# The chunk ahead of three norms done by halves of its output columns, in a fused two-model transformer kernel

## The diff under test

The last chunk ahead of norms 1, 2 and 3 is done by `gemm_m`, m outermost, so that its first output tile (x tile 6) ends half a chunk earlier. VectorE adds tile 6 to x, and ScalarE squares it, ahead of their splits of a later chunk; tile 7 follows at the end. The squares of tiles 6 and 7 are no longer added by VectorE: TensorE sums the rest and tile 6 at the start of the gap (`tile_sums(k, 6)`), and tile 7 later, with a bank for each 128 tokens. The sums then stand one or two chunks earlier in the gaps of norms 1 and 2, the broadcast one earlier in those of norms 2 and 3. The copy of the rows goes from before h's tile 0 to after it, for norms 2 and 3; the columns after norm 2 go into the next GEMM. `gemm_m` needs both halves of its weights at its start, and frees the first half of them at three quarters of the chunk instead of a half. Other hunks rename semaphores.

```diff
+        SUM_BANK = {1: (0, 1, 4, 5), 2: (0, 1, 4, 5), 3: (4, 5)}
+            def gemm_m(n, hi, lo, cols, at=same, bank=None):
+                start_chunk(n, at)
+                pe.wait_ge(lo_ready, at(n + 1))
...
+                for m in range(2):
+                    for k in range(KT):
+                        o = ps[:, bank + m, 0:cols.stop - cols.start]
...
+                        if m and k == KT // 2 - 1:
+                            last.then_inc(half_used, 1)
+                    last.then_inc((half_done, gemm_done)[m], 1)
 tile_pairs:
+                        if k == 2 and c == 0:
+                            ada_columns(10, ADA_GAP[1])
+            def tile_sums(k, tile):
+                if tile == 6:
+                    pe.wait_ge(sq_used, 3 * k + 3)
+                    pe.wait_ge(sq_tile, k)
+                    parts = (acc2[:, 0], sq[:, 1, 0])
+                else:
+                    pe.wait_ge(sq_done, 4 * k + 4)
+                    parts = (sq[:, 1, 1],)
+                for j, bank in enumerate(SUM_BANK[k]):
+                    for i, part in enumerate(parts):
+                        last = mm(ps[:, bank, 0:1], part[:, j * P:(j + 1) * P], ones[:, 0:1], start=(tile == 6 and i == 0),
+                                  stop=(tile == 7))
+                if tile == 7:
+                    last.then_inc(ss_done, 1)
             def norm_gap(k, group, gap, sums_at, broadcast_at):
+                tile_sums(k, 6)
                 for i in range(ADA_GAP[gap]):
                     if i == sums_at:
-                        norm_sums(k)
+                        tile_sums(k, 7)
...
-                ada_columns(group, ADA_GAP[gap])
+                if k != 2:
+                    ada_columns(group, ADA_GAP[gap])
-                for c in (2, 3):
-                    gemm_f(N_WOUT[l] + c, h_hi, h_lo, width, None, bank=WOUT_BANK[l][c])
+                gemm_f(N_WOUT[l] + 2, h_hi, h_lo, width, None, bank=WOUT_BANK[l][2])
+                gemm_m(N_WOUT[l] + 3, h_hi, h_lo, width, bank=WOUT_BANK[l][3])
-                    norm_gap(1, 5, 0, 3, 5)
+                    norm_gap(1, 5, 0, 2, 5)
-                    norm_gap(3, 11, 2, 2, 4)
+                    norm_gap(3, 11, 2, 1, 3)
+                        elif l == 0 and c == 7:
+                            gemm_m(n, g_hi, g_lo, width, at)
-                    norm_gap(2, 10, 1, 3, 4)
+                    norm_gap(2, 10, 1, 1, 3)
 ScalarE, ahead of split_hi(n + 2, parts=(0,)) in the last chunk:
+            def squares_6(k):
+                w = NORMS[k][3]
+                act.wait_ge(sq_used, 3 * k + 1)
+                act.wait_ge(x_tile, k)
+                A(sq[:, 1, 0, 0:w], x[:, 6, 0:w], ACT.Square).then_inc(sq_tile, 1)
 VectorE:
+                        gated(n, 6, l, 16, bank=WOUT_BANK[l][3], halves=1 + 5 * l, ms=(0,))
+                        split_lo(n + 2, parts=(0,))
+                        gated(n, 6, l, 16, bank=WOUT_BANK[l][3], halves=1 + 5 * l, ms=(1,))
...
-                    if c:
+                    if c in (1, 2):
                         add_squares(2 * l + 1, c)
-                    norm(3, mlp_gain, rows_at=0, rows_done=A_GAP3 + ADA_GAP[2])
+                    norm(3, mlp_gain, rows_at=1, rows_done=A_GAP3 + ADA_GAP[2])
-                    norm(2, mixer_gain, rows_at=0, rows_done=A_GAP3)
+                    norm(2, mixer_gain, rows_at=1, rows_done=A_GAP3)
```

More of the change, by code:

```diff
@@ L277, in build_program @@
         out_ready, stored = sem("out_ready"), sem("stored")
-        last_tile, last_x, xg_done, sums_8 = sem("last_tile"), sem("last_x"), sem("xg_done"), sem("sums_8")
+        xg_done = sem("xg_done")
         eps_set = sem("eps_set")
+        half_done, x_tile, sq_tile = sem("half_done"), sem("x_tile"), sem("sq_tile")
         act_step, dve_step = sem("act_step"), sem("dve_step")
@@ L505, in gemm_f @@
                 last.then_inc(gemm_done, 1)
+            def gemm_m(n, hi, lo, cols, at=same, bank=None):
+                start_chunk(n, at)
+                pe.wait_ge(lo_ready, at(n + 1))
+                s = n % 2
+                bank = 2 * s if bank is None else bank
+                for m in range(2):
+                    for k in range(KT):
+                        o = ps[:, bank + m, 0:cols.stop - cols.start]
+                        wh, wl = w_hi[:, s, k, m * P:(m + 1) * P], w_lo[:, s, k, m * P:(m + 1) * P]
+                        mm(o, wh, hi[:, k, cols], start=(k == 0), stop=False)
+                        mm(o, wh, lo[:, k, cols], start=False, stop=False)
+                        last = mm(o, wl, hi[:, k, cols], start=False, stop=(k == KT - 1))
+                        if m and k == KT // 2 - 1:
+                            last.then_inc(half_used, 1)
+                    last.then_inc((half_done, gemm_done)[m], 1)
             def gemm_f_pair(n, hi, lo, cols, ready, at=same, free=(None, None), early=KT - 2):
@@ L635, in norm_sums @@
                 if k:
-                    pe.wait_ge(sq_last, k)
+                    pe.wait_ge(sq_last, k - 3)
                 parts = (acc2[:, 0], sq[:, 1, 0])[:2 if k else 1]
@@ L1148, in last_chunk @@
                         last = mm(o, wl, g_hi[:, k, 0:SEQ], start=False, stop=(k == KT - 1))
-                    last.then_inc(last_tile, 1)
+                    last.then_inc(half_done, 1)
             def last_norm():
@@ L1155, in last_norm @@
                     if i:
-                        pe.wait_ge(sums_8, i)
+                        pe.wait_ge(sq_tile, 3 + i)
                     for j in range(2):
@@ L1229, in squares @@
                 w = NORMS[k][3]
-                if n is not None:
+                if n is not None and not (j == 3 and 1 <= k <= 3):
                     act.wait_ge(psum_free, n + 1)
-                if j == 3:
+                if j == 3 and not 1 <= k <= 3:
                     act.wait_ge(sq_used, 3 * k + 1)
+                if j == 3 and 1 <= k <= 3:
+                    act.wait_ge(psum_free, n + 1)
+                    A(sq[:, 1, 1, 0:w], x[:, 7, 0:w], ACT.Square).then_inc(sq_done, 1)
+                    return
                 dst = acc2[:, :, 0:w] if j == 0 else sq[:, j % 2, :, 0:w]
@@ L1261, in norm_root @@
                 act.wait_ge(ss_done, k + 1)
-                A(small[:, S_STD:S_STD + w // P], ps[:, 4, 0:w // P], ACT.Sqrt, bias=sm(S_EPS), scale=1.0 / D)\
-                    .then_inc(std_ready, 1)
+                total, std = ps[:, 4, 0:w // P], small[:, S_STD:S_STD + w // P]
+                if k in (1, 2):
+                    total, std = ps[:, :, 0].rearrange("p (a b) -> p a b", a=2)[:, :, 0:2], std.rearrange("p (a b) -> p a b", a=2)
+                elif k == 3:
+                    total = ps[:, 4:6, 0]
+                A(std, total, ACT.Sqrt, bias=sm(S_EPS), scale=1.0 / D).then_inc(std_ready, 1)
             def norm(k, before=None):
@@ L1399, in _ @@
                     n = N_WOUT[l] + c
+                    if c == 3:
+                        squares_6(2 * l + 1)
                     split_hi(n + 2, parts=(0,))
@@ L1422, in quarter @@
                         ends = l == 1 and it is None and c == 7
+                        if it is None and l == 0 and c == 7:
+                            squares_6(2)
                         if not ends:
@@ L1612, in ffn @@
                             for m in range(2):
-                                act.wait_ge(last_x, m + 1)
-                                A(sq[:, 1, m, 0:SEQ], x[:, 6 + m, 0:SEQ], ACT.Square).then_inc(sums_8, 1)
+                                act.wait_ge(x_tile, 3 + m + 1)
+                                A(sq[:, 1, m, 0:SEQ], x[:, 6 + m, 0:SEQ], ACT.Square).then_inc(sq_tile, 1)
                                 if m == 0:
@@ L1936, in attention, with gated @@
                     out_lo(q0 + q)
-            def gated(n, tile0, l, part, at=same, bank=None):
-                dve.wait_ge(gemm_done, at(n + 1))
+            def gated(n, tile0, l, part, at=same, bank=None, halves=None, ms=(0, 1)):
+                if halves is None:
+                    dve.wait_ge(gemm_done, at(n + 1))
                 bank = tile0 % 4 if bank is None else bank
-                for m in range(2):
+                for m in ms:
+                    if halves is not None:
+                        dve.wait_ge(*((half_done, halves), (gemm_done, n + 1))[m])
                     for s in range(2 - l):
@@ L1947, in gated @@
                                    ALU.mult, ALU.add)
-                last.then_inc(psum_free, 1)
+                    if halves is not None and m == 0:
+                        last.then_inc(x_tile, 1)
+                if ms[-1] == 1:
+                    last.then_inc(psum_free, 1)
             def added(n, tile0, at=same, freed=1):
@@ L2111, in _ @@
                     n = N_WOUT[l] + c
-                    split_lo(n + 2, parts=(0,))
-                    gated(n, 2 * c, l, 16, bank=WOUT_BANK[l][c])
+                    if c < 3:
+                        split_lo(n + 2, parts=(0,))
```

(21 more changed lines are left out.)

## The program it belongs to

```python
for l in range(2):
    sa, ca, ga, sm, cm, gm = ada_params(c, w_ada[l], b_ada[l])      # silu(c) @ w_ada + b_ada, and the same for ctx
    h  = modulate(rms_norm(x, g_mix[l]), sa, ca)                    # norms 0 and 2 of the kernel
    u, q, k, v = split_heads(h @ w_in[l])
    mix = concat(pool_mixer(u), head_out(diff_attn(rope(q), rope(k), v)))
    x = x + ga * (mix @ w_out[l])
    x = x + gm * (square(relu(modulate(rms_norm(x, g_mlp[l]), sm, cm) @ w_mlp1[l])) @ w_mlp2[l])   # norms 1 and 3
    # layer 0 does the same to ctx
# then a second stack: MoBA and gated linear attention, conv FFN, a recurrent block, conv FFN, final norm
```

## Where the time went without the edit

| | |
|---|---|
| median of 3 runs | 1604.48 us (1603.7 to 1606.81) |
| profiled execution | 1603.38 us, span 1601.6 us |
| TensorE matmul busy | 1561.5 us, 97% |
| VectorE busy | 1099.7 us, 69% |
| ScalarE busy | 751.4 us, 47% |
| chain that ended last | TensorE 85%, VectorE 7%, ScalarE 4% |
| TensorE idle for h_lo ahead of the GEMM after norm 2 | 2.0 us |
| TensorE idle ahead of the sums (4 places) | 2.7 us |

### Profiler output for the unedited kernel

How to read it: one execution, slowest core, us unless ns; L and a number is a source line. 1 busy time by engine, 2 the same in 40 slices (tenths; PEclk the granted TensorE clock), 3 DMA queues, 4 the chain that set the end, 5 groups by cost and what they waited for, 6 DMA issues and landing times.

```text
span 1601.6 us, 27547 instructions
## 1 busy us (share of the span) xinstructions
PE 1561.5 (97%) x11262; PEld 1416.9 (88%) x11262; DVE 1099.7 (69%) x1686; ACT 751.4 (47%) x1079; POOL 105.7 (7%) x106
## 2 busy tenths in 40 slices
PE   8999999999999999998999999999999998999998
PEld 5797677888888886978999998999999998999998
DVE  4835758655574665767665668558787889887786
ACT  4214724222231333264444455657564668665554
POOL 0100100000000000000000010201020200020110
PEclk9999999999999999999999999999999999999999
DMA  9861253332342432325544543235555544545551
GB/s 395 323 234 60 102 231 141 122 141 105 131 157 105 143 121 103 132 79 211 183 163 179 189 179 107 82 130 189 182 184 184 184 158 158 186 183 186 184 184 53
DMA packets 36238, 258.82 MB, mean 162 GB/s; under 512 B 4055, under 2 KB 4056, under 8 KB 5168
## 3 DMA queue, kind: packets, MB, share of 16 engines
q1 hardware_dynamic: 29664, 211.85, 36.2%
q0 software_dynamic: 6480, 45.63, 7.4%
HBM read 256.41 MB, written 1.05 MB: 161 GB/s over the span
## 4 chain that ended last, share of the span: by engine, by line
PE 85%; DVE 7%; ACT 4%; issue 2%; DMA 1%; SPq 0%; DVEq 0%; ACTq 0%
PE ps L500 18%; PE ps L502 18%; PE ps L501 18%; PE ps L519 4%; PE ps L521 4%; PE ps L520 4%; PE ps L589 2%; PE ps L590 2%; PE ps L591 2%; DMA ada_r<-in_w_ada 1%; PE ps L605 1%; DVE w_lo L1726 1%; ACT w_hi L1224 1%; DVE small L1861 1%; PE ps L717 1%
## 5 line engine op out<-in xcount | busy, mean ns | idle before, releaser
L1224 ACT ACTIVATE w_hi<-w_raw 128x1024 fp32r<-128x1024 f32 x380 | 398.1, 1056 | 540.6 <-PE ps L502 309.7
L1726 DVE TENSOR_TENSOR w_lo<-w_raw,w_hi 128x1024 fp32r<-128x1024 f32 x380 | 467.0, 1233 | 156.4 <-ACT w_hi L1224 153.0
L500 PE MATMUL ps<-h_hi,w_hi 128*128 128x256 f32 (+1 forms) x1584 | 485.3, 306 | 5.8 <-issue 2.8
L501 PE MATMUL ps<-h_lo,w_hi 128*128 128x256 f32 (+1 forms) x1584 | 483.0, 305 | 0.0
L502 PE MATMUL ps<-h_hi,w_lo 128*128 128x256 f32 (+1 forms) x1584 | 483.0, 305 | 0.0
L500 PEld LDWEIGHTS ps<-h_hi,w_hi 128*128 128x128 f32 x1584 | 303.4, 192 | 21.5 <-issue 5.5
L502 PEld LDWEIGHTS ps<-h_hi,w_lo 128*128 128x128 f32 x1584 | 303.4, 192 | 12.7
L501 PEld LDWEIGHTS ps<-h_lo,w_hi 128*128 128x128 f32 x1584 | 303.4, 192 | 12.3
L519 PE MATMUL ps<-g_hi,w_hi 128*128 128x256 f32 (+1 forms) x448 | 140.4, 313 | 0.0
L520 PE MATMUL ps<-g_lo,w_hi 128*128 128x256 f32 (+1 forms) x448 | 140.4, 313 | 0.0
L521 PE MATMUL ps<-g_hi,w_lo 128*128 128x256 f32 (+1 forms) x448 | 140.4, 313 | 0.0
(11 more groups left out here) (357 smaller groups left out, 2380.6 us busy)
## 6 DMA issues: line engine op xcount, KB each, us to landing
w_raw<-in_w_stream SPq DMA_DIRECT2D x190, 1024.0 KB, 4.8
ada_r<-in_w_ada POOLq DMA_DIRECT2D x20, 1024.0 KB, 5.1
ada_g<-in_w_ada POOLq DMA_DIRECT2D x16, 1024.0 KB, 6.9
ada_r<-in_w_ada SPq DMA_DIRECT2D x4, 1024.0 KB, 15.8
ada_g<-in_w_ada SPq DMA_DIRECT2D x4, 1024.0 KB, 25.8
ada_s<-in_w_ada POOLq DMA_DIRECT2D x4, 1024.0 KB, 5.1
x<-in_x_in SPq DMA_DIRECT2D x2, 1024.0 KB, 6.7
pmat<-in_pool_mats POOLq DMA_DIRECT2D x2, 1024.0 KB, 7.4
```

Source lines behind the costliest of these rows:

```text
L500: mm(o, wh, hi[:, k, cols], start=(k == 0), stop=False)
L501: mm(o, wh, lo[:, k, cols], start=False, stop=False)
L1224: A(w_hi[:, n % 2, k, :].rearrange("p k n -> p (k n)"), w_raw[:, n % 4, k.start * CH:k.stop * CH], ACT.Copy)\
L1726: TT(w_lo[:, n % 2, k, :].rearrange("p k n -> p (k n)"), w_raw[:, n % 4, k.start * CH:k.stop * CH], w_hi[:, n % 2, k, :].rearrange("p k n ...
```

## Measured

Run time stayed within half a per cent, down by 0.3%.

| | before | changed |
|---|---|---|
| median | 1604.84 us (1602.51 to 1606.81, 8 runs) | 1599.72 us (1596.26 to 1601.88, 8 runs) |
| ratio, 95% interval | | 0.997 [0.9962, 0.9979] |
| the same again, on another chip | 1603.75 us (17 runs) | 1599.83 us (7 runs), 0.997 [0.9959, 0.9981] |
| span of the profiled execution | 1601.6 us | 1600.0 us |

What follows compares the result with a forecast made beforehand. TensorE was taken to bound the kernel, the change acting only in three norm gaps. Gains of 0, 2.1 and 0.6 us (2.7) plus an expected 1.0 for the clock gave 1601.0 us, 8 in 10 between 1597.5 and 1604.5.

Steps and rivals of the forecast that it cites:

- Norm 1 worth nothing: Norm 1's gap: the 0.93 us wait goes, four added one-column matmuls cost 0.9 us, broadcast starts where it did; worth 0.
- Norm 2's earlier GEMM: Norm 2's gap: sums and broadcast come earlier, the GEMM starts 2.6 us earlier, columns inside it cost 0.5; worth 2.1 us.
- The reordering: Norm 2: VectorE does h_raw 0 before the rows, h_lo 0 by about 616.2; columns inside the GEMM cost 0.5 us.
- Norm 3's start: Norm 3's gap: VectorE's split delays tile 7's addition, yet TensorE starts the GEMM about 0.6 us earlier; worth 0.6 us.
- The clock: After norms 2 and 3: each half-clock stretch costs about 1.6 us, four chances in ten to go; expected 1.0 us.
- The slower side: Norm 1's gap or the others: a new or longer clock drop costs 5 us against 2, so 1608 us; slower 0.09.

## Afterwards

### Why the prediction came out nearly right, and where it was off

The forecast was 1601.0 us, 3.5 us less than the 1604.48 known then; measured were 1599.72 against 1604.84, 5.1 us less, and 1599.83 against 1603.75 on another chip, 3.9 less. Its own terms (2.1 and 0.6 for earlier starts, 1.0 for the clock) sum to 3.7 us, so 1600.8; and four chances in ten of 1.6 us, twice, are 1.3 and not 1.0.

**Main cause.** TensorE lost less time to its half clock around norms 2 and 3, and the first tile of h came earlier there. From the start of norm 2's gap to a fixed point behind it (the same matmul in every kernel) the changed kernel took 45.26 us in one profile and 43.79 in another, the kernel before 47.34; behind norm 3 it took 31.75 twice against 32.49; behind norm 1 58.26 against 58.36. Together 2.9 or 4.4 us, by whether gap 2 still has its one half-clock stretch; the timed interval is 3.4 to 6.1. Dummy matmuls in the waits of the kernel before, with nothing taken out of the chain, held the clock and took 2.55 us off norm 2 and 0.42 off norm 3, and 1603.59 became 1601.23 us. So 3.0 of the 4.4 us are the clock, and the shorter chain with its reordering is 1.3 us (1.0 and 0.3) and norm 1 0.1. The timed runs point the same way: the mean granted clock of the kernel before was 0.991 to 0.995 in its 50 runs beside the experiments, that of the changed one 0.995 to 0.998 in its 15. At the same 0.995 the seven runs of the kernel before took 1602.21 to 1602.55 us and the four of the changed one 1600.34 to 1601.88, 1.5 us less by their medians, which is near the chain's share. Which part of the change keeps the clock is not shown: the changed kernel still waits 2.12 us ahead of the GEMM behind norm 2.

**Norm 1 worth nothing: right.** It was argued that one wait of 0.93 us goes, that four one-column matmuls at 0.22 come, and that the broadcast stays behind five modulation chunks: it started 7.34 us into the gap against 7.44. With norm 1 alone changed the kernel took 1603.73 us beside 1603.75.

**Norm 2's earlier GEMM: right in size, mixed in cause.** It was put 2.6 us earlier; it came 9.86 instead of 12.34 us into the gap, 2.5 earlier. With the clock still falling once behind it, the gap was worth 2.1 us, as the prediction had it. Of the 2.5 us, 1.0 is the clock: with the dummy matmuls alone the broadcast took 1.12 us instead of 2.08 and the GEMM started 11.34 us into the gap. The prediction counted this shorter broadcast among the gains of the chain, on the condition that the clock does not fall first; the condition held in all four profiles of kernels with norm 2 done by halves.

**The reordering: counted, but not seen as a condition.** Copying the rows after h's first tile, with the columns of norm 2 in the next GEMM, gained nothing alone that the times show (1604.36 us beside 1603.59). The change without it took 1601.07 us, and at norm 3 it was worth nothing (32.52 us to the fixed point against 32.49 before): the earlier broadcast leaves a modulation chunk behind it, and the copy of the rows, which stands ahead of the first tile of h on VectorE, waits for that chunk. With both, 31.75.

**Norm 3's start: mis-sized.** It was put 0.6 us earlier; it came 0.32 earlier. That VectorE's split would hold up tile 7's addition was right: it ended 1.54 us into the gap, 0.99 before.

**The clock: the step that failed.** The prediction gave each of the two stretches at half clock behind the gaps four chances in ten to go and 1.6 us if it did. Behind norm 3 it was absent from all four profiles of kernels with norm 3 done by halves, behind norm 2 from three of four, so by these few profiles the chance was set too low. The cost was wrong in one of the two places: 1.5 us behind norm 2, where two chunks are multiplied a tile and TensorE is the slower, but 0.42 behind norm 3, where each tile of h comes 0.9 us after the last and TensorE waits for it at full clock anyway. With both gone it is 1.9 us; with the 1.0 us of the stretch inside norm 2's gap, which the shorter broadcast stands for, that makes the clock's 3.0. So the total came near in part by luck: norm 3's start and the cost of its stretch were put too high, the chances too low.

**The slower side** (a new drop in norm 1's gap, 1608 us) did not come: none of the four profiles with norm 1's new form lost clock there.

### What to carry to other kernels

Where TensorE waits for a norm, read the granted clock ahead of and behind the wait before pricing it: of 4.4 us here 3.0 were half clock, and dummy matmuls in the waits found that share without taking anything out of the chain. A stretch at half clock cost here only what TensorE would not have waited anyway, so price it by the engine that paces that stage (1.5 us against 0.4). And when work is put behind a broadcast, look at what on the next engine waits for that work: the earlier broadcast of norm 3 was worth nothing until the copy of the rows was moved behind the first tile.

### What the runs showed of the hardware

- **The clock fell without a long idle time.** Before norm 2's first stretch TensorE had idled 0.93 us and then done eight one-column matmuls over 1.8 us; the broadcast, one chunk later, ran at half clock and took 2.08 us. The same sequence at norm 1 had 1.00 in two profiles and a half-clock stretch from 238 us on in two others, so the sequence alone does not decide it.
- **The same instructions, with and without the drop.** The changed kernel's GEMM behind norm 2 started at half clock in one profile and at full clock in the other, after the same wait of 2.12 us. The Trainium skill, page "TensorE: Matmul & The Clock Gate", section "What's actually happening", says of a kernel's first matmuls that the monitor's window is free-running and is not reset by the kernel's start, so that the point of a transition varies from run to run. The two profiles (45.26 and 43.79 us to the fixed point) would fit that, but no run here shows that it is the cause.
- **One-column matmuls are not cheap.** Each is two records and a load of 128 columns; 8 took 1.8 us and 4 took 1.0 us at norm 2, 0.22 to 0.25 us each, 2.8 us up to a GEMM that starts 9.86 us into the gap.
- **The spread of the timed runs follows the mean clock in part.** In 33 runs of the kernel before, those at 0.995 had a median of 1602.3 us and those at 0.992 of 1604.6; in the first 8 of the changed kernel 0.998 went with 1596.26 and 0.995 with 1601.43 and 1601.88. But in its later 7, the five at 0.997 spread over 3 us, from 1597.93 to 1600.98.
